# Expert loop of a decoder step: the down product of a turn between the halves of the next turn's gate and up products

### Which function is being tuned?

```python
def hier_moe(h, w_rg, w_re, w_gate, w_up, w_down):
    ...
    comb = jnp.sum(jax.nn.one_hot(eid, N_EXPERTS, dtype=jnp.float32) * wts[..., None], axis=1)
    act = jax.nn.silu(jnp.einsum('nd,edf->nef', xf, w_gate)) * jnp.einsum('nd,edf->nef', xf, w_up)
    act = act * comb.astype(act.dtype)[..., None]
    return jnp.einsum('nef,efd->nd', act, w_down).reshape(b, t, dm)
```

### Which lines change?

TensorE's order becomes: third and fourth quarter of this turn's gate and up products, turning of the next turn's rows, first and second quarter of the next turn's gate and up products, then activation transposes and down product of this turn. SyncE issues the loads in the order in which TensorE now uses the buffers: first two quarters of gate and up, down weights of the turn before, last two quarters of gate and up. The last turn is taken out of TensorE's and VectorE's loops (their loops run one pair fewer, a number that is kept in a second element of `pairs`); it turns no further rows. GpSimd's and ScalarE's code is the same. The core of the diff:

```diff
@@ -1893,24 +1894,38 @@
             gathered = [sem(f"e_gathered{v}") for v in range(2)]
             UP = slice(NS, P)
 
-            def turns(eng, body):
-                n = eng.value_load(pairs[0:1, 0:1], min_val=NE // 2, max_val=TURNS_MAX // 2)
+            def turns(eng, body, last=None):
+                n = eng.value_load(pairs[0:1, 1:2], min_val=NE // 2 - 1, max_val=TURNS_MAX // 2 - 1) if last \
+                    else eng.value_load(pairs[0:1, 0:1], min_val=NE // 2, max_val=TURNS_MAX // 2)
                 with eng.Fori(0, n) as i:
                     for u in range(2):
                         body(i * 2 + u, u, i)
+                if last:
+                    body(n * 2, 0, n)
+                    last(n * 2 + 1, 1, n)
 
             with nc.Block() as block:
                 @block.sync
                 def _(sp):
 
                     n = sp.value_load(pairs[0:1, 0:1], min_val=NE // 2, max_val=TURNS_MAX // 2)
-                    with sp.Fori(1, n * 2) as turn:
-                        e = sp.value_load(experts[0:1, bass.ds(turn, 1)], min_val=0, max_val=NE - 1)
-                        before = sp.value_load(experts[0:1, bass.ds(turn - 1, 1)], min_val=0, max_val=NE - 1)
-                        for used, loads in expert_loads(e):
+                    expert_of = lambda turn: sp.value_load(experts[0:1, bass.ds(turn, 1)], min_val=0, max_val=NE - 1)
+
+                    def load(turn, e, before, pieces):
+                        for used, loads in expert_loads(e)[pieces]:
                             sp.wait_ge(used, turn)
                             for dst, src, loaded in loads:
                                 sp.dma_start(dst, src, cond=(e > before)).then_inc(loaded, 16)
+
+                    e, before = expert_of(1), expert_of(0)
+                    load(1, e, before, slice(0, 4))
+                    with sp.Fori(2, n * 2) as turn:
+                        e, previous, earlier = expert_of(turn), expert_of(turn - 1), expert_of(turn - 2)
+                        load(turn, e, previous, slice(0, 2))
+                        load(turn - 1, previous, earlier, slice(4, 8))
+                        load(turn, e, previous, slice(2, 4))
+                    before_last = sp.value_load(pairs[0:1, 1:2], min_val=NE // 2 - 1, max_val=TURNS_MAX // 2 - 1) * 2
+                    load(before_last + 1, expert_of(before_last + 1), expert_of(before_last), slice(4, 8))
 
                 @block.gpsimd
                 def _(pool):
@@ -1949,19 +1964,17 @@
                                 mm = pe.transpose(bank[6 + h][:, k * NS:k * NS + NS], rows_in[:, u, 8 * h + k:D:KC], ident[0:NS, 0:NS])
                             mm.then_inc(h_turned, 1)
 
-                    turn_rows(0, 0, 0)
-
-                    def step(turn, u, i):
+                    def gate_up(turn, u, quarters):
                         pe.wait_ge(h_copied, turn * 2 + 2)
-                        for q in range(4):
+                        for q in quarters:
                             pe.wait_ge(gu_loaded[q], turn * 32 + 32)
                             for c in range(4 * q, 4 * q + 4):
                                 pe.matmul(bank[4 + u][0:NS, :], hT[:, u, c, :], w_g[:, c, :], start=(c == 0), stop=(c == KC - 1))
                                 mm = pe.matmul(bank[4 + u][UP, :], hT[:, u, c, :], w_u[:, c, :], start=(c == 0), stop=(c == KC - 1))
                             mm.then_inc(gu_used[q], 1)
-                        turn_rows(turn + 1, 1 - u, i + u)
+
+                    def down(turn, u):
                         pe.wait_ge(act_ready, turn + 1)
-                        pe.wait_ge(h_copied, turn * 2 + 3)
                         pe.sem_inc(pe_passed, 1)
                         for k in range(4):
                             mm = pe.transpose(bank[6][:, k * NS:k * NS + NS], act_w[UP, k:FF:4], ident[UP, UP])
@@ -1975,7 +1988,20 @@
                                 lane = slice(NS * (n % 2), NS * (n % 2) + NS)
                                 mm = pe.matmul(bank[2 * u + n // 2][lane, :], actT[:, q, :], w_d[:, q, 512 * n:512 * n + 512], start=(q == 0), stop=(q == 3))
                             mm.then_inc(d_used[q], 1)
-                    turns(pe, step)
+
+                    def step(turn, u, i):
+                        gate_up(turn, u, (2, 3))
+                        turn_rows(turn + 1, 1 - u, i + u)
+                        gate_up(turn + 1, 1 - u, (0, 1))
+                        down(turn, u)
+
+                    def last(turn, u, i):
+                        gate_up(turn, u, (2, 3))
+                        down(turn, u)
+
+                    turn_rows(0, 0, 0)
+                    gate_up(0, 0, (0, 1))
+                    turns(pe, step, last)
 
                 @block.scalar
                 def _(act):
@@ -2000,16 +2026,17 @@
 
                     drain(0, 0)
 
-                    def step(turn, u, i):
+                    def step(turn, u, i, more=True):
                         dve.wait_ge(silu_ready, turn + 1)
                         dve.scalar_tensor_tensor(out=act_w[UP, :], in0=bank[4 + u][UP, :],
                                                  scalar=row_w[UP, bass.ds(turn, 1)], in1=gate[UP, :],
                                                  op0=ALU.mult, op1=ALU.mult).then_inc(act_ready, 1)
-                        drain(turn + 1, 1 - u)
+                        if more:
+                            drain(turn + 1, 1 - u)
                         dve.wait_ge(d_used[3], turn + 1)
                         dve.wait_ge(y_stored, turn * 32)
                         dve.tensor_copy(y[:, u, 1, :], bank[2 * u + 1]).then_inc(y_copied_d, 1)
-                    turns(dve, step)
+                    turns(dve, step, lambda turn, u, i: step(turn, u, i, False))
 
 
         with ExitStack() as scope:
```

More of the change, by code:

```diff
@@ L1700, in trunk @@
         end_of_era()
-        pairs = sb(top, "pairs", [1, 1], I32)
+        pairs = sb(top, "pairs", [1, 2], I32)
         experts = sb(top, "experts", [1, TURNS_MAX + 2], I32)
@@ L1860, in _ @@
                                         cst("tile_over")[:, 1:5].unsqueeze(1).to_broadcast([P, PAIRS, 4]), ALU.is_ge))
-                    dve.tensor_copy(pairs[:, :], total[:, 1:2])
+                    dve.tensor_copy(pairs[:, 0:1], total[:, 1:2])
+                    dve.tensor_scalar(pairs[:, 1:2], total[:, 1:2], -1.0, None, ALU.add)
                     L(dve.reduce_sum(rank[:, 2, :], past[:, :, :], AX))
```

### Where does the old version spend its time?

How to read it: one execution, slowest core, us unless ns; L and a number is a source line. 1 busy time by engine, 2 the same in 40 slices (tenths; PEclk the granted TensorE clock), 3 DMA queues, 4 the chain that set the end, 5 groups by cost and what they waited for, 6 DMA issues and landing times. The chain is left out here.

```text
span 2138.4 us, 18827 instructions
## 1 busy us (share of the span) xinstructions
PE 1705.9 (80%) x7209; PEld 963.4 (45%) x7209; DVE 409.8 (19%) x847; ACT 277.0 (13%) x557; POOL 72.9 (3%) x97
## 2 busy tenths in 40 slices
PE   4699999969994788888679966866778878788780
PEld 2254445546553555677544444836322322232330
DVE  1020100001223343333320024013100000000004
ACT  1100000112220232332210012010000000000001
POOL 0000000000000000000000000000001001001000
PEclk9899999988995899755589988685779878889885
DMA  5265243342200544000154060027699699969975
GB/s 227 108 255 197 85 144 104 104 154 100 102 6 21 165 139 147 10 1 1 30 187 157 0 236 1 0 82 285 244 391 386 270 392 407 393 228 402 394 305 170
DMA packets 112007, 375.86 MB, mean 176 GB/s; under 512 B 16702, under 2 KB 54502, under 8 KB 82162
## 3 DMA queue, kind: packets, MB, share of 16 engines
q1 hardware_dynamic: 106258, 334.87, 41.6%
q0 software_dynamic: 5552, 31.99, 4.6%
q10 hardware_dynamic: 144, 8.26, 0.9%
HBM read 386.21 MB, written 26.49 MB: 193 GB/s over the span
## 5 line engine op out<-in xcount | busy, mean ns | idle before, releaser
L1959 PE MATMUL bank<-w_g,hT_e 128*64 128x512 f32 x576 | 252.5, 597 | 0.9 <-DVE hT_e L1998 0.9
L1960 PE MATMUL bank<-w_u,hT_e 128*64 128x512 f32 x576 | 252.5, 597 | 0.0
L1976 PE MATMUL bank<-w_d,actT 128*64 128x512 f32 x576 | 167.1, 746 | 9.7 <-ACT actT L1987 9.7
L1959 PEld LDWEIGHTS bank<-w_g,hT_e 128*64 128x64 f32 x576 | 79.4, 138 | 167.0 <-issue 167.0
L836 PE MATMUL bank<-subT,w 128*128 128x504 f32 (+1 forms) x320 | 134.5, 550 | 0.0
L638 PE MATMUL bank<-raw,hT 128*128 128x512 f32 (+1 forms) x320 | 131.7, 573 | 1.9 <-PEq L235 1.9
L1949 PE MATMUL bank<-const,rows_in 64*128 64x64 f32 x304 | 37.9, 305 | 107.9 <-DMA rows_in<-scratch_hn,slot 107.9
L638 PE MATMUL bank<-w_in,hT 128*128 128x512 f32 (+2 forms) x320 | 123.7, 547 | 0.0
L406 PE MATMUL bank<-w_out,mixT 128*128 128x512 f32 x256 | 112.6, 601 | 3.3 <-PEq L235 3.3
L1976 PEld LDWEIGHTS bank<-w_d,actT 128*64 128x64 f32 x576 | 49.7, 172 | 114.5 <-issue 114.5
L638 PEld LDWEIGHTS bank<-raw,hT 128*128 128x128 f32 x320 | 61.5, 193 | 69.2 <-issue 69.0
(11 more groups left out here) (355 smaller groups left out, 1910.4 us busy)
## 6 DMA issues: line engine op xcount, KB each, us to landing
w_g<-in_w_exp_gate SPq DMA_DIRECT2D x72, 1024.0 KB
w_u<-in_w_exp_up SPq DMA_DIRECT2D x72, 1024.0 KB
w_d<-in_w_exp_down SPq DMA_DIRECT2D x72, 1024.0 KB
w_out<-in_w_out SPq DMA_DIRECT2D x4, 4096.0 KB
raw<-in_w_in SPq DMA_DIRECT2D x3, 4096.0 KB, 16.7
w_in<-in_w_in SPq DMA_DIRECT2D x2, 4096.0 KB, 13.4
k_in<-in_cache_sel_k SPq DMA_DIRECT2D x64, 128.0 KB
v_in<-in_cache_sel_v SPq DMA_DIRECT2D x64, 128.0 KB, 2.4
```

The source lines that it names most:

```text
L1959: pe.matmul(bank[4 + u][0:NS, :], hT[:, u, c, :], w_g[:, c, :], start=(c == 0), stop=(c == KC - 1))
L1960: mm = pe.matmul(bank[4 + u][UP, :], hT[:, u, c, :], w_u[:, c, :], start=(c == 0), stop=(c == KC - 1))
L1976: mm = pe.matmul(bank[2 * u + n // 2][lane, :], actT[:, q, :], w_d[:, q, 512 * n:512 * n + 512], start=(q == 0), stop=(q == 3))
```

### What were the times without the change?

| what | value |
|---|---|
| time, median of 3 runs | 2146.67 us (2144.58 to 2152.5) |
| the profiled execution's own time | 2140.42 us |
| its span in the trace | 2138.4 us |
| PE (TensorE matmul) busy | 1705.9 us (80%) |
| DVE, ACT, POOL busy | 409.8, 277.0, 72.9 us |
| first gate product to first load of the closing section | about 1514 to 2100 us of the span |
| L1959 and L1960, gate and up matmuls | 576 each, busy 252.5 us each, mean 597 ns |
| L1976, down matmuls | 576, busy 167.1 us, mean 746 ns |
| bytes moved by DMA in the whole span | 375.86 MB |

### What happened to the run time?

Change in run time: +5.9%.

The changed kernel takes 2272.07 us (median of 4 runs, 2269.74 to 2275.84) against 2145.62 us before: 1.059 times the time, 95% interval 1.055 to 1.063, 126 us more. Its profiled execution has a span of 2267.9 us (before 2138.4).

The account below looks back on a forecast made before the run. The prediction took the loop through GpSimd's queue, not products or weights, as the bound: 7.7 us a turn less perhaps 0.4, 7.3 x 17 = 124 us, about 10 back, a loss of about 114 us: 2261 us, 2228 to 2285.

Parts of the forecast that it names:

- the loop through GpSimd's queue: Loaded turns: down product, y store, gather, turned rows take 20.2 us, set the pace and stay unchanged by the change.
- What comes into the loop: Each loaded turn: half a gate and up product, 6.9 us, plus about 0.8 us until hT is copied; 7.7 us.
- the clock: Low after each idle stretch, it now slows gate and up instead of the down product; counted as no difference.
- The term that was mis-sized: Weight queue idle for part of a longer turn: perhaps 0.4 us less a turn, leaving 7.3 x 17 = 124 us.
- The way to the other side: Gather (4.8 us against 9.2) and scatter (some 2.7 us) speed up every turn: about 2147 us; within 0.5%: 0.04.
- The last turn: It has no rows to turn and half its gate and up product already done: about 10 us back.

### Why was the prediction right?

**The main cause.** The change put half a gate and up product into a loop that sets the length of a turn: down product, scatter of y, gather of the next rows, turning of these rows, and again a down product. GpSimd gathers no rows before the last y is stored, and in the changed order that wait covers less work and delays more. A turn took 32.45 us before and 40.59 after, over 16 turns; that is 130.1 against a loss of 126 us in the time and 129.5 us in the span; the first turn added 7.7, and the last gave 10.6 back. It was shown twice. With the gather issued two turns ahead, so that it no longer waits for the y store, the changed kernel took 2108.7 us instead of 2272.07, and TensorE's wait for rows fell from 226.2 to 8.0 us. And with one quarter moved instead of two, a turn took 36.9 us, between 32.5 and 40.6.

**What bounds the stage.** The forecast took the loop through GpSimd's queue, and neither the products nor the weights, for the bound. That held. TensorE waits for rows 226.2 us in the changed kernel, in 17 turns, which is 13.3 us a turn where some 13 were forecast, and for weights not at all. With the same early gather in the kernel before, the time fell only from 2142.45 to 2128.8 us, since the weights are the next bound close below: TensorE then waited 60.1 us for weights, and the DMA share in the loaded turns of the kernel before is about 1.0 already.

**What comes into the loop.** Forecast: 6.9 us of products and 0.8 us of waiting for the copied rows, 7.7 us a turn. In a loaded turn of the changed kernel (2072 to 2113 us of the span) these are 8.6 and 0.86 us, and the down product behind them is 7.1 us instead of the 8.5 to 10.0 before. The difference is the clock, which had been taken to be low after each idle stretch, and to shift cost from the down product to gate and up without a change in sum. Low it was: where the earlier trace rows has 0.54 over 10 us that begin with such a stretch, the clock was 0.50 at the start of the product behind each of the 17 waits for rows, the down product in the kernel before and gate and up in the changed one. The sum nearly held: 33.9 us more in gate and up, 37.8 us less in the down products. Over 16 turns the stretch from the first copy of hT to the copy of y, which holds these products and waits, grew from 11.6 to 19.1 us, so by 7.5 us against the 7.7. In the turn of the timeline the granted clock is 0.50 from 2090 us, 3.5 us after TensorE's last product, and the first pairs of gate and up matmuls behind the wait start 0.85 to 0.90 us apart instead of 0.43. So in these traces whatever product came first after the wait paid for the slow clock.

**The term that was mis-sized.** The forecast took 0.4 us a turn off, for transfers that would speed up in a queue that is idle part of the time: 7.3 us a turn. The sign was wrong. GpSimd's wait for the scatters went from 101.2 to 106.4 us in 17 turns, 0.3 us more in each, and the gather's median landing from 9.2 to 9.5 us. Together, the stretch from the copy of y to the next first copy of hT grew by 0.7 us a turn, from 20.8 to 21.5, where 0.4 less was forecast. The measured growth of a turn is 8.13 us, 0.8 above the forecast. Over 17 turns that is 14 us, enough for the 11 us by which the forecast's 2261 us lies below the 2272.07 measured. The queue did fall idle, but at the wrong time: in the turn looked at the DMA share was 1.02 and 1.01 while the scatter and the gather were under way and 0.33 in the 10 us after. What the gathers took went with the share while they ran, and not with its average over the turn. Of 16 gathers, 14 ran at a DMA share of 1.01 or 1.02, and from their issue to the first copy of hT it took 10.4 to 12.2 us; the two at 0.46 and 0.45, beside which no weights are loaded, took 6.4 and 6.6 us.

**The way to the other side.** The strongest case against the forecast was that scatter and gather would speed up by all of 7.1 us a turn in an emptier queue and cancel the loss, near 2147 us. It was doubted because the weights, some 32 us of loading from the first quarter's issue (an estimate: 188.76 MB of weights for the 15 further loads of the stage are 12.6 MB each, 33 us at the 381 GB/s of the earlier trace rows), would still cover most of the gather. That doubt was right, by the share of 1.01 or 1.02 of the 14 gathers just named. Once at each of the two turns that load nothing GpSimd's wait for the scatters was only 4.1 us, against 5.5 to 7.3 us elsewhere; but it had been shorter still there before the change, 3.4 and 3.5 us, so the change gave nothing back at these turns either.

**The last turn.** Forecast about 10 us back; it gave 10.6.

**The order of the loads**, which the change altered as well and which the forecast gave no price, works the other way. With the old order of loads and the new order of products the kernel took 2283.08 us, 11 us more than with both changed. GpSimd's wait for the scatters grew by 10 us, and with it TensorE's wait for the rows. For 6.4 of them the reason shows: once at each of the two turns that load nothing the scatters ran at a DMA share of 0.86 and 0.85 instead of 0.65 and 0.64, so beside more of the weights, and GpSimd waited 7.3 us for them instead of 4.1. The reason of the rest stays open.

**What stays open.** The span has 4.3 us more ahead of the expert loop and 2.0 us less behind it; no run looked at these. Once the gather is early, the changed order takes 2108.7 us and the old one 2128.8. Of the 18.0 us between their spans 11.2 come from the last turn and 7.0 from the 16 turns before it. That the 7.0 come from DMA engines that idle less around the turns that load nothing (11.2 us instead of 21.3) is read from the traces, and no run changed that alone.

### What carries over to other kernels?

Before work is moved to fill an engine's wait, follow the wait to what releases it, and that to what releases it in turn: if the way leads back to the same engine, the wait is part of a loop, and work that is moved behind it lengthens the loop instead of filling it. Break the loop first (here one early gather and a second set of index columns); the same reordering that cost 126 us with the loop in place won 20 us without it. And before idle time of a queue is counted as a gain for a short transfer, look at the share while that transfer runs: here the weight queue's share fell from 80.5% to 67.1% on the average, but 14 of 16 gathers ran at a DMA share of 1.01 or 1.02, and the median landing was 9.5 us against 9.2.

### What did the runs show of the hardware?

The weight queue's share of the DMA engines fell from 80.5% to 67.1% over the expert stage, and the small transfers beside it did not get shorter: GpSimd waited 106.4 us for the scatters against 101.2, the gather's median landing was 9.5 us against 9.2, and 14 of 16 gathers ran at a DMA share of 1.01 or 1.02, while in the turn looked at the 10 us after the gather had a share of 0.33. After 14 us of an idle TensorE the granted clock stood at 0.50, and of the gate and up matmuls behind the turned rows the first three pairs took 1.06 to 1.12 us each and the fourth 0.90, and 0.59 once it had risen to 1.00; with a wait half as long in the kernel before (6.5 us ahead of the turning at 1822.84), the clock was 0.50 at the start of the down product instead, which took 8.6 us; in the changed kernel, at a clock of 1.00 over its first 1.5 us, it took 7.1.
